# Full-array one-hot products and last-tile transposes in an eight-core encoder layer

### Which function is being tuned?

```python
def reference(x, p, ln_g, w_in, qn_a, kn_a, qn_b, kn_b, w_out, w_ple, w_pgate, rel_bias):
    ...
    for i in range(DEPTH):
        h = rms_norm(x, ln_g[i])
        proj = h @ w_in[i]
        qa, ka, va, ga, qb, kb, vb, gb = jnp.split(proj, list(SPLITS), axis=-1)

        qa = rms_norm(qa.reshape(B, S, N_HEADS_A, HEAD_DIM), qn_a[i]) * scale
        ka = rms_norm(ka.reshape(B, S, N_HEADS_A, HEAD_DIM), kn_a[i])
        va = va.reshape(B, S, N_HEADS_A, HEAD_DIM)
        ya = mixture_of_dilations(qa, ka, va, rel_bias).reshape(B, S, D_A)

        qb = apply_rope(rms_norm(qb.reshape(B, S, N_HEADS_B, HEAD_DIM), qn_b[i]), cos, sin) * scale
        kb = apply_rope(rms_norm(kb.reshape(B, S, N_KV_B, HEAD_DIM), kn_b[i]), cos, sin)
        vb = vb.reshape(B, S, N_KV_B, HEAD_DIM)
        yb = gqa_dense_blocks(qb, kb, vb)

        y = jnp.concatenate([ya * jax.nn.silu(ga), yb * jax.nn.silu(gb)], axis=-1)
        x = x + y @ w_out[i]

        x = x + (p[i] @ w_ple[i]) * jax.nn.sigmoid(x @ w_pgate[i])
    return x
```

### What does the change do?

The bias table gets a 128x128 tile and the one-hot matrix 128 rows; GpSimd clears the table tile, the lower 64 rows of the one-hot matrix and the lower 64 rows of the last dilated key tile at the start of the kernel. The strip products use 128 rows and 128 columns of weights, and all dilated and query transposes use 128 rows and the whole identity.

```diff
--- before.py
+++ after.py
@@ -222,7 +222,6 @@
         x_n2 = alloc(ctx, "x_rows2", [P, D_MODEL])
         small = alloc(ctx, "small", [P, 256])
         gains = alloc(ctx, "gains", [P, 5, HD])
-        relb_r = alloc(ctx, "relb_split", [2 * N_BUCKETS, NA], F32R)
 
         with ExitStack() as st:
             KTA = alloc(st, "KTA", [P, 2, NA // 2, KEYS_A], F32R)
@@ -248,7 +247,7 @@
         with ExitStack() as st:
             onehot_in = alloc(st, "onehot_in", [2 * N_BUCKETS, STRIP])
         with ExitStack() as st:
-            onehot = alloc(st, "onehot", [2 * N_BUCKETS, STRIP], F32R)
+            onehot = alloc(st, "onehot", [P, STRIP], F32R)
         with ExitStack() as st:
             late_vb_in = alloc(st, "late_vb_loaded", [P, VB_PAIRS, 2, 512])
         with ExitStack() as st:
@@ -270,6 +269,7 @@
         with ExitStack() as st:
             sq = alloc(st, "sq", [P, 2, 512])
             rope_tmp = alloc(st, "rope_tmp", [P, 2, 512])
+            relb_r = alloc(st, "relb_split", [P, P], F32R)
         with ExitStack() as st:
             probs = alloc(st, "probs", [P, max(2 * SEQ, 3 * PAD_A)])
         with ExitStack() as st:
@@ -331,6 +331,7 @@
         xn_sq = sem("xn_sq")
         x_first = [sem(f"x_first{i}") for i in range(2)]
         relb_split, onehot_set = sem("relb_split"), sem("onehot_set")
+        relb_zero, rest_zero = sem("relb_zero"), sem("rest_zero")
         x_hi, x_lo = sem("x_hi"), sem("x_lo")
         w_in_s = [sem(f"w_in_s{i}") for i in range(LO_CELLS)]
         w_hi, w_lo_pool, w_lo_dve = sem("w_hi"), sem("w_lo_pool"), sem("w_lo_dve")
@@ -653,6 +654,11 @@
 
             gp.memset(msx, 1.0)
             gp.memset(ones, 1.0).then_inc(ones_set, 1)
+            gp.memset(relb_r[:, :].bitcast(F32), 0.0).then_inc(relb_zero, 1)
+            gp.wait_ge(relb_zero, 1)
+            gp.memset(onehot[2 * N_BUCKETS:, :].bitcast(F32), 0.0).then_inc(rest_zero, 1)
+            gp.memset(raw[HD:, LAST_M, :], 0.0).then_inc(rest_zero, 1)
+            gp.wait_ge(rest_zero, 2)
 
             def zero_pad(j):
 
@@ -698,7 +704,7 @@
             for s in range(S_GATES, S_VA):
                 if s == STEPS[2].stop:
                     gp.wait_ge(bias_in, 48)
-                    gp.tensor_copy(onehot[:, :], onehot_in[:, :]).then_inc(onehot_set, 1)
+                    gp.tensor_copy(onehot[0:2 * N_BUCKETS, :], onehot_in[:, :]).then_inc(onehot_set, 1)
                 if by_pool(s):
                     split_slice(s)
 
@@ -983,8 +989,10 @@
             def bias_table():
 
                 dv.wait_ge(bias_in, 48)
-                link(dv.tensor_copy(relb_r[0:N_BUCKETS], relb))
-                dv.tensor_tensor(relb_r[N_BUCKETS:], relb, relb_r[0:N_BUCKETS].bitcast(F32), ALU.subtract)\
+                dv.wait_ge(relb_zero, 1)
+                split = [relb_r[part * N_BUCKETS:(part + 1) * N_BUCKETS, 0:NA] for part in range(2)]
+                link(dv.tensor_copy(split[0], relb))
+                dv.tensor_tensor(split[1], relb, split[0].bitcast(F32), ALU.subtract)\
                     .then_inc(relb_split, 1)
 
 
@@ -1349,11 +1357,12 @@
             def strip(b):
 
                 n0, n1 = 512 * b, min(512 * b + 512, STRIP)
-                dst = strip_bank(b)[:, 0:n1 - n0]
+                dst = ps[:, 7 - b % 2, 0:n1 - n0]
                 if b == 0:
                     pe.wait_ge(bias_in, 48)
                     pe.wait_ge(relb_split, 1)
                     pe.wait_ge(onehot_set, 1)
+                    pe.wait_ge(rest_zero, 2)
                     pe.wait_ge(raw_dve, 4)
                 elif b == 1:
                     pe.wait_ge(raw_act, 4)
@@ -1373,11 +1382,10 @@
                     pe.wait_ge(item_lo, j - 1)
                 for t in range(4):
                     if i < 8:
-                        src = raw[item_rows(i), i, t * P:(t + 1) * P]
+                        src = raw[:, i, t * P:(t + 1) * P]
                     else:
                         src = rawKB[:, 4 * (i - 8) + t, :, :].rearrange("p h d -> p (h d)")
-                    n = src.shape[0]
-                    ins = pe.transpose(item_bank(j)[:, t * P:t * P + n], src, ident[0:n, 0:n])
+                    ins = pe.transpose(item_bank(j)[:, t * P:(t + 1) * P], src, ident[:, :])
                 ins.then_inc(item_t, 1)
 
             def scores(u):
```

### Where does the old version spend its time?

One profiled execution on the slowest core, in us unless ns is written; L12 is line 12 of the kernel. 1 busy time (PEld: TensorE's weight loads), 2 busy tenths in 40 slices (PEclk: granted clock), 3 DMA queues, 4 the chain that ended last, 5 costly groups with the idle time before them and its releaser, 6 DMA issues.

```text
span 197.4 us, 3132 instructions; the slowest of 8 cores (196.1 to 197.4 us)
## 1 busy us (share of the span) xinstructions
PE 191.4 (97%) x1067; PEld 160.1 (81%) x1067; DVE 152.4 (77%) x272; ACT 133.0 (67%) x251; POOL 67.6 (34%) x94
## 2 busy tenths in 40 slices
PE   7999999999999999999999999999999999998992
PEld 3588888888998889987788877899988989876892
DVE  5468878811999899899899977898878974587841
ACT  4467656602978897896799525698978985555810
POOL 0000000042525520000000199999997996410000
PEclk9999999999999999999999999999999999999999
DMA  6999999999999999937211710279888814689011
GB/s 154 245 297 345 321 315 332 246 225 225 296 301 312 284 323 259 203 86 124 90 53 53 175 42 2 76 184 142 181 155 262 157 34 114 169 177 305 36 53 53
DMA packets 22527, 36.54 MB, mean 185 GB/s; under 512 B 2208, under 2 KB 9120, under 8 KB 22512
## 3 DMA queue, kind: packets, MB, share of 16 engines
q1 hardware_dynamic: 21360, 32.16, 61.5%
q10 hardware_dynamic: 1152, 4.19, 7.3%
HBM read 35.78 MB, written 0.57 MB: 184 GB/s over the span
## 4 chain that ended last, share of the span: by engine, by line
PE 59%; DVE 23%; POOL 6%; ACT 4%; DMA 4%; issue 3%; ACTq 0%; POOLq 0%; DVEq 0%
PE ps L1271 12%; PE ps L1273 12%; PE ps L1272 12%; PE ps L1430 4%; PE ps L1446 4%; DVE KTA L1069 4%; DVE w_low L962 4%; PE ps L1318 4%; DMA w_loaded<-w_pgate_d 4%; PE ps L1333 4%; PE ps L1398 2%; PE ps L1399 2%; ACT w_high L735 2%; DVE KTB L1069 1%; ACT KTA L804 1%
## 5 line engine op out<-in xcount | busy, mean ns | idle before, releaser
L1271 PE MATMUL ps<-w_high,hT 128*128 128x512 f32 (+1 forms) x166 | 59.5, 359 | 0.0
L1273 PE MATMUL ps<-w_low,hT 128*128 128x512 f32 (+1 forms) x166 | 58.3, 351 | 0.0
L1272 PE MATMUL ps<-w_high,hT 128*128 128x512 f32 (+1 forms) x166 | 58.3, 351 | 0.0
L962 DVE TENSOR_TENSOR w_low<-w_loaded,w_high 128x512 fp32r<-128x512 f32 x57 | 37.5, 698 | 10.6 <-ACT w_high L735 10.4
L735 ACT ACTIVATE w_high<-w_loaded 128x512 fp32r<-128x512 f32 x57 | 33.9, 624 | 14.8 <-PE ps L1273 5.8
L1271 PEld LDWEIGHTS ps<-w_high,hT 128*128 128x128 f32 x166 | 31.2, 188 | 5.0 <-issue 0.5
L1273 PEld LDWEIGHTS ps<-w_low,hT 128*128 128x128 f32 x166 | 31.2, 188 | 4.6
L1272 PEld LDWEIGHTS ps<-w_high,hT 128*128 128x128 f32 x166 | 31.3, 188 | 4.2
L666 POOL CAST w_high<-w_loaded 128x512 fp32r<-128x512 f32 (+1 forms) x17 | 9.0, 527 | 56.5 <-PE ps L1273 48.7
L667 POOL TENSOR_TENSOR w_low<-w_loaded,w_high 128x512 fp32r<-128x512 f32 (+1 forms) x17 | 21.3, 1251 | 1.4
L1193 DVE TENSOR_TENSOR PT<-ps,PT 128x512 fp32r<-128x512 f32 (+1 forms) x32 | 18.4, 617 | 3.7 <-ACT PT L902 3.7
(11 more groups left out here) (202 smaller groups left out, 374.4 us busy)
## 6 DMA issues: line engine op xcount, KB each, us to landing
w_loaded<-stream_d SPq DMA_DIRECT2D x48, 256.0 KB, 10.9
x_rows<-x_rows_d ACTq DMA_DIRECT2D x8, 512.0 KB, 8.6
hT_loaded<-stream_d SPq DMA_DIRECT2D x7, 512.0 KB, 11.9
w_loaded<-w_out_d SPq DMA_DIRECT2D x13, 256.0 KB, 3.9
w_loaded<-w_pgate_d SPq DMA_DIRECT2D x13, 256.0 KB, 5.4
U<-strip_scratch SPq DMA_DIRECT2D x8, 216.0 KB, 7.1
w_loaded<-stream_d SPq DMA_DIRECT2D x8, 128.0 KB, 11.6
U<-strip_scratch SPq DMA_DIRECT2D x8, 128.0 KB, 7.5
```

Source lines behind the costliest of these rows:

```text
L962: dv.tensor_tensor(low(s), loaded(s), high(s).bitcast(F32), ALU.subtract).then_inc(w_lo_dve, 1)
L1271: pe.matmul(dst, lhs[0], rhs[0], start=first, stop=False, skip_group_check=skip)
L1272: pe.matmul(dst, lhs[1], rhs[0], start=False, stop=False, skip_group_check=skip)
L1273: return pe.matmul(dst, lhs[0], rhs[1], start=False, stop=last, skip_group_check=skip)
```

### How long did it take before?

| | before |
|---|---|
| time of the kernel, median of 3 runs | 198.52 us |
| span of the profiled execution, slowest core | 197.4 us |
| spans of the 8 cores | 196.1 to 197.4 us |
| PE busy | 191.4 us (97%) |
| DVE busy | 152.4 us (77%) |
| ACT busy | 133.0 us (67%) |
| POOL busy | 67.6 us (34%) |
| chain that ended last | PE 59%, DVE 23%, POOL 6%, ACT 4% |
| L1362 strip products | 3, first at 60.0 us, last at 70.4 us |
| L1380 transposes of 64 rows | 4, at 98.3 us |

### What was predicted before the run?

The chain of waits was taken to leave TensorE after the second strip product for VectorE and ScalarE, so only 0.37 us of 1.0 us counted. The sum was written 198.52 - 0.35 = 198.15 us, range 197.6 to 198.6 us.

### Faster or slower?

Change in run time: -0.84%.

The changed kernel takes 196.88 us (median of 4 runs, 196.69 to 196.96). Its ratio to the kernel before is 0.9916, with a 95% interval of 0.9901 to 0.9932: 1.7 us faster, where 0.35 us were predicted and the range ended at 197.6 us.

What follows compares the result with a forecast made beforehand.

Steps and rivals of the forecast that it cites:

- What a partial-array product costs: Around each strip product on TensorE: some 0.28 us extra, 0.86 us against 0.58 us undisturbed; three strips give 0.84 us.
- The 0.12 us for 256 columns: Undisturbed TensorE pace assumed for a 256-column product around the first strip, beside 0.23 us for 512 columns.
- the last key tile's four transposes: Partial-array transposes on TensorE after the strips: perhaps 0.16 us, part of 1.0 us of TensorE time.
- only a part of it counts: Of 1.0 us TensorE time, 0.37 us before the second strip's end moves VectorE's chain: 0.28 first strip, about 0.09 second.
- a wait at the first scores at 115 us: At the first score products, the gain from third strip and transposes becomes a longer TensorE wait, at 115.37.
- The clears: Three GpSimd clears added by the change: they fall into GpSimd's idle time before 39 us.
- the start 0.5 us late that was feared: At kernel start, GpSimd's clears slow VectorE's warm-up operand clear, delaying TensorE 0.5 us: 198.7 us; chance of slower 0.12.

### Why the gain was 1.7 us and not 0.35

**The main cause is the address of hT, which the prediction did not look at.** It counted what the diff does to instructions and put the new place of a tile at nothing, without a reason; that is the step that failed. The old bias table took 32 bytes of each partition ahead of hT, the stationary operand of the projections; with the table gone from there, hT starts at byte 161664 and no longer at 161696. From 20 to 48 us, where no changed instruction runs, the 128x512 products then follow each other in 0.2267 us in place of 0.2333 us, and TensorE leads by 1.25 us at 52 us. With the table moved alone, and every instruction as before, the kernel took 0.9919 of the time before (0.9886 to 0.9952); the whole change took 0.9916 (0.9901 to 0.9932). In the mean span of the eight cores, which varies less, the move alone gave 1.07 us (196.32 to 195.25 us) and the whole change 1.76 us (194.56 us). With the whole change but hT kept at its old address the pace was 0.2333 us again, the ratio 0.9986 (0.9962 to 1.0010) and the mean span 196.20 us. With hT put at 161664 and the tensors before it at addresses of neither kernel, the pace was 0.2267 us and the mean span 195.43 us, 0.86 us less than before on that chip; with all tensors before it at their new places and hT 64 bytes higher it was 0.2333 us (the mean span of its one execution, 195.60 us, was low all the same; its 256-column products were faster).

**That lead lies on the path.** The chain stays on TensorE until the second strip product (the second of the three products that make the bias strip) and only then passes to VectorE. All that is won before 65 us moves both: VectorE's sum of the second strip started at 64.47 us and not at 65.67 us. Behind that point a lead of TensorE alone ends at the next wait: with the table moved alone, TensorE waited 0.5 us for VectorE at the first attention scores.

**What a partial-array product costs was right.** 0.28 us for each strip was predicted, from the rows around one; with hT at its old address the three became 0.29, 0.28 and 0.28 us shorter. The 0.12 us for 256 columns in that step does not stand in the rows it names, but the trace has 0.118 us. The Trainium skill, TensorEngine Tiling (Array Packing), Key Properties, says that "Changing tiling mode (not just tile) drains the TensorE"; the trace agrees as far as it goes, since the cost stood on both sides of the 64-row product (the starts before it, at it and behind it were 0.20, 0.32 and 0.34 us apart) and went away when it took the full array. For the last key tile's four transposes 0.16 us were predicted; with hT at its old address, where the pace of their neighbours is as before, the stretch around them went from 1.06 to 0.91 us.

**That only a part of it counts was right, and the size nearly.** It was predicted that what comes before the end of the second strip, 0.37 us, moves VectorE's chain, and that the rest turns into a wait at the first scores at 115 us. With hT at its old address TensorE led by 0.84 us at 75 us and by 0.27 us at 98 us and at 120 us; the mean span was 0.12 us shorter. But most was given back at another place than forecast: at 89 us, where a transpose waits 0.6 us for VectorE to norm a key tile, and only then a little at the first scores. (The sum as written, 198.52 - 0.35, is 198.17 us; the 198.15 us that were predicted go with 0.37 us.)

**The clears cost nothing that was found.** They were forecast to fall into GpSimd's idle time, and run from 0.8 to 2.7 us. With them, TensorE's first product starts at 1.46 us as before, so the start 0.5 us late that was feared did not come, and the kernel with all of the change but the address is no slower than the one before.

**What stays open: 0.57 us that neither part gives alone.** 1.07 us by the address and 0.12 us by the instructions are 1.19 us of mean span, and the whole change gives 1.76 us. In the traces the parts add up until 156 us: TensorE then leads by 1.16 us with the table moved, by 0.28 us with hT at its old address, and by 1.53 us with the whole change. The rest is made, in these traces, of pauses that the one with the table moved alone has and the one of the whole change has not: TensorE stood idle 0.16 to 0.55 us near 17 us on four cores, 0.39 to 0.85 us near 158 us on three, and 0.25 and 0.53 us near 179 us on two; with the whole change, at these places, only once, 0.35 us near 158 us on one core. The stretches from 12 to 52, 157 to 163 and 178 to 183 us are 0.62 us shorter together with the whole change, in the mean of the cores. Where they were followed back, on one core for each of the three places, the chain led to the landing of a transfer: of hT, of a block of the bias strip, of the last weights. Why these landed in time with the whole change, by the change itself, by the chip or by chance, no run shows.

**Open too: why 161664 is the fast one.** Of four addresses, 161536, 161664, 161696 and 161728, it alone gave 0.2267 us, though 161536 is a multiple of 128 too. It may be the distance to the moving operand or to a boundary; neither was tried.

### What carries over to other kernels?

When a change removes, adds or resizes a tile, write down which hot operands change address, and time the new placement with the old instructions before crediting the instructions. Compare the start-to-start pace of products that nobody touched: 6.7 ns on each of some hundred and seventy products is 1.1 us, and easily overlooked. When the parts of a change, timed apart, do not add up to the whole, compare the mean span of all cores: the time of the slowest one varied by 1.6 us between runs of the kernel before, the mean span by 0.5 us. A product on part of the array in a stream of full ones cost 0.28 us around it here, but a lead that TensorE wins by it lasts only to its next wait for another engine.

### What did the runs show of the hardware?

In these kernels the pace of fp32r products with 512 moving columns depends on where the stationary operand starts: 0.2267 us at 161664 in three kernels, 0.2333 us at 161696 in two and at 161728 in two, on all eight cores, and 0.2323 to 0.2333 us, by core, at 161536 in one, at a granted clock of full speed. Products with 256 columns order the addresses otherwise: 40 starts took 4.80 us at 161664 and 4.73 us at 161696.

At 161728 the cores of one program differed: 40 starts of 256-column products took 4.53 us on seven cores and 4.71 us on one with the tensors before hT 32 bytes lower than in the kernel before, and 4.53 us on four cores and 4.71 us on four with them at that kernel's addresses. So of these addresses none is the best for both widths, alignment to 64 or 128 bytes does not tell it, and at two of the four addresses something beside the address, which no run shows, chooses between two paces.
